# Hybrid attention/SSM encoder layer on eight cores: the modulation prologue and the SSM power tables are divided differently among TensorE, VectorE and GpSimd

## What was changed

- Prologue: w_ada is stored in another layout. Its scale half is multiplied with silu(c) on TensorE (64 matmuls of one column, the sum over rows kept in PSUM); the shift half is still accumulated by VectorE, over 1024 columns in place of 2048. The bias of u is a sum of 32 one-column matmuls of the raw weights with shift1 (before, VectorE accumulated a 512-column row and 4 matmuls reduced it). x of tile 0 is loaded ahead of w_ada, and its cast, Gram sum and 1/rms are made during the prologue. Of `small`, `ident_f` and `ones_f`, each has its own wait. All four steps of dve_par are in the prologue.
- W powers: VectorE, in tiles 1 to 4 (direction 0) and 6, 8, 10, 12 (direction 1), stored by SyncE's queue at tiles 5 and 13.
- X and Y: GpSimd, in 8 pieces of half the size, with buffers of their own, so that they wait for no W store.
- w_in's q, k, v rows: loaded and scaled in every second tile from 5 to 19; the bias matmuls are at tile 21.
- Look-ahead of Gram and sum of squares is 1 tile up to tile 5, then 2. Cosine/sine tables are requested one tile earlier.

```diff
 def sp_0(e):
-    for n in range(8):
-        if n >= 6:
-            e.wait_ge(s_acc, n - 5)
-        e.dma_start(out=wring[n % 6][:], in_=w_ada.ap()[n * 128:(n + 1) * 128, 0:2048]).then_inc(s_wr[n % 6], 16)
-    e.dma_start(out=wsu[:], ...)
-    for ti in range(2): ... xt[ti] ...
+    sp_0_x(e, 0)
+    for m in range(8):
+        e.dma_start(out=adas[m][:]..., in_=w_ada.ap()[m]).then_inc(s_wr[m // 4], 16)
+    for kc in range(8):
+        e.dma_start(out=adah[kc][:], in_=w_ada.ap()[8 + kc]).then_inc(s_wr[2 + kc // 2], 16)
+    for h in range(2):
+        e.dma_start(out=wsu[:, 4 * h:4 * h + 4, :], ...).then_inc(s_wu[h], 16)
+    sp_0_x(e, 1)
 def pe_0(e):
-    e.wait_ge(s_acc, 8)
-    for jj in range(2): ... 8 matmuls each of acc0 with ones_f ...
-    e.wait_ge(s_acu, 8)
-    for j in range(4): ... acu with ones_f ...
+    for m in range(8):
+        if m % 4 == 0:
+            e.wait_ge(s_wr[m // 4], 64)
+        for kc in range(8):
+            i = e.matmul(out=ps_vb[:, m:m + 1], lhsT=adas[m][:, kc, :], rhs=silu_c[:, kc:kc + 1], ...)
+        if m == 3:
+            pe_a_sum(e, 0)
+    i.then_inc(s_ppar, 1)
+    e.wait_ge(s_acc, 8)
+    for j in range(8): ... acc0 with ones_f ...
+    e.wait_ge(s_dv0, 3)
+    for kc in range(8):
+        if kc % 4 == 0:
+            e.wait_ge(s_wu[kc // 4], 16)
+        for j in range(4):
+            i = e.matmul(out=ps_b[:, 8 + j:9 + j], lhsT=wsu[:, kc, j * 128:(j + 1) * 128], rhs=modc[:, kc:kc + 1], ...)
     i.then_inc(s_wb, 1)
+def dve_w(e, dr, levs):      # the operations of pool_tab's W loop, for the levels given
+    ...
+WQ_T = tuple(range(5, 21, 2))
+W_T = {1: (0, (0, 1, 2)), 2: (0, (3, 4)), 3: (0, (5,)), 4: (0, (6,)),
+       6: (1, (0, 1, 2)), 8: (1, (3, 4)), 10: (1, (5,)), 12: (1, (6,))}
 def pool_tab(e):
     e.wait_ge(s_a32, 10)
-    e.wait_ge(s_ld0, 64)
-    e.wait_ge(s_wb, 1)
+    e.wait_ge(s_ld0, 48)
     e.wait_ge(s_sin, 3)
-    for dr in range(2):
-        ... memsets, 7 levels of W, two stores of Wt ...
     for src, neg, dst, kks in ((Bb, None, Xb_s, (16, 24)), (CT, CTn, Yb_s, (8, 32))):
-        for dr in range(2):
+        for qh in range(4):
...
 def dve_a_tile(e, ti):
-    if ti < 4:
-        dve_par(e, ti)
-    if 4 <= ti < 12:
-        dve_wq(e, ti - 4)
+    if ti in W_T:
+        dve_w(e, *W_T[ti])
+    if ti in WQ_T:
+        dve_wq(e, WQ_T.index(ti))
```

More of the change, by code:

```diff
@@ L66, in build @@
     consts = din("consts", [128, 1344])
-    w_ada = din("w_ada", [D, 2 * D])
+    w_ada = din("w_ada", [16, 128, D])
     waT = din("waT", [32, 128, 1024])
@@ L136, in build @@
         s_wr = [sem(f"s_wr{i}") for i in range(6)]
-        s_acu = sem("s_acu")
+        s_wv = sem("s_wv")
         s_wq = sem("s_wq")
-        s_wu = sem("s_wu")
+        s_wu = [sem(f"s_wu{i}") for i in range(2)]
+        s_sm = sem("s_sm")
         s_xt = [[sem(f"s_xt{i}{h}") for h in range(2)] for i in range(2)]
@@ L161, in build @@
         es.enter_context(pa)
-        win_b = sb("win_b", [128, 8, 2048], BF16, pa)
+        win_u = sb("win_u", [128, 8, 512], BF16, pa)
+        with ExitStack() as pw:
+            adas = [sb(f"adas{i}", [128, 8, 128], F32, pw) for i in range(6)]
+        win_q = sb("win_q", [128, 8, 1536], BF16, pa)
         xt = [sb(f"xt{i}", [128, 8, TA], F32, pa) for i in range(2)]
@@ L172, in build @@
         with ExitStack() as p0:
-            wring = [sb(f"wring{i}", [128, 2048], F32, p0) for i in range(3)]
+            gapx = sb("gapx", [128, 4096], F32, p0)
+            adas += [sb(f"adas{i}", [128, 8, 128], F32, p0) for i in range(6, 8)]
             wsu = sb("wsu", [128, 8, 512], F32, p0)
@@ L185, in build @@
             tb2 = sb("tb2", [128, 32, 16], F32, p0)
[L186 to L191, removed]
+            gap1 = sb("gap1", [128, (32768 - 4608 - 4 * (NCOLS + 96 + NK) - 384 - 3 * 5120 - 4096 - 1024 - 2 * 2048) // 4], F32, p0)
+            adah = [sb(f"adah{i}", [128, 1024], F32, p0) for i in range(8)]
+            acc0 = sb("acc0", [128, 1024], F32, p0)
             lrli = small[:, NCOLS:NCOLS + 96].rearrange("p (a q) -> p a q", a=3)
@@ L197, in build, with sp_0_x @@
             ps_vb = ps("ps_vb", [128, 512], F32, p0)
+        def sp_0_x(e, ti):
+            for h in range(2):
+                e.dma_start(out=xt[ti][:, 4 * h:4 * h + 4, :], in_=xothT.ap()[ti][:, 4 * h:4 * h + 4, :]).then_inc(s_xt[ti][h], 16)
         def sp_0(e):
-            for n in range(8):
-                if n >= 6:
-                    e.wait_ge(s_acc, n - 5)
-                e.dma_start(out=wring[n % 6][:], in_=w_ada.ap()[n * 128:(n + 1) * 128, 0:2048]).then_inc(s_wr[n % 6], 16)
[L204 to L207, removed]
+            sp_0_x(e, 0)
+            for m in range(8):
+                e.dma_start(out=adas[m][:].rearrange("p k n -> p (k n)"), in_=w_ada.ap()[m]).then_inc(s_wr[m // 4], 16)
+            for kc in range(8):
+                e.dma_start(out=adah[kc][:], in_=w_ada.ap()[8 + kc]).then_inc(s_wr[2 + kc // 2], 16)
+            for h in range(2):
+                e.dma_start(out=wsu[:, 4 * h:4 * h + 4, :],
+                            in_=bass.AP(w_in, 1536 + 4 * h * 128 * 2048, [[2048, 128], [128 * 2048, 4], [1, 512]])).then_inc(s_wu[h], 16)
+            sp_0_x(e, 1)
         def sp_p8(e):
@@ L211, in sp_p8, with sp_wst @@
             e.dma_start(out=P8_s.ap(), in_=P8[:].rearrange("p a q k -> p (a q k)")).then_inc(s_ld0, 16)
+        def sp_wst(e, dr):
+            e.wait_ge(s_wv, dr + 1)
+            for comp in range(2):
+                e.dma_start(out=W_s.ap()[:, comp, 16 * dr:16 * dr + 16, :], in_=Wt[:, comp, :, :]).then_inc(s_tab, 16)
         def sp_wq(e, n):
@@ L225, in pe_0 @@
         def pe_0(e):
-            e.wait_ge(s_ld0, 48)
-            e.wait_ge(s_acc, 8)
[L228 to L233, removed]
-            e.wait_ge(s_acu, 8)
-            for j in range(4):
-                i = e.matmul(out=ps_b[:, 8 + j:9 + j], lhsT=acu[:, j * 128:(j + 1) * 128], rhs=ones_f[:, 0:1],
-                             start=(j == 0), stop=(j == 3), skip_group_check=True)
+            e.wait_ge(s_th, 1)
+            for m in range(8):
+                if m % 4 == 0:
+                    e.wait_ge(s_wr[m // 4], 64)
+                for kc in range(8):
+                    i = e.matmul(out=ps_vb[:, m:m + 1], lhsT=adas[m][:, kc, :], rhs=silu_c[:, kc:kc + 1],
+                                 start=(m == 0 and kc == 0), stop=(m == 7 and kc == 7), skip_group_check=True)
+                if m == 3:
+                    pe_a_sum(e, 0)
+            i.then_inc(s_ppar, 1)
+            e.wait_ge(s_ld0, 32)
+            e.wait_ge(s_acc, 8)
+            for j in range(8):
+                i = e.matmul(out=ps_mb[:, j:j + 1], lhsT=acc0[:, j * 128:(j + 1) * 128], rhs=ones_f[:, 0:1],
+                             start=(j == 0), stop=(j == 7), skip_group_check=True)
+            i.then_inc(s_ppar, 1)
+            e.wait_ge(s_dv0, 3)
[3 more added lines that the diff above has]
+                for j in range(4):
+                    i = e.matmul(out=ps_b[:, 8 + j:9 + j], lhsT=wsu[:, kc, j * 128:(j + 1) * 128], rhs=modc[:, kc:kc + 1],
+                                 start=(kc == 0 and j == 0), stop=(kc == 7 and j == 3), skip_group_check=True)
             i.then_inc(s_wb, 1)
@@ L248, in act_0 @@
         def act_0(e):
-            e.dma_start(out=small[:], in_=smallT.ap()).then_inc(s_ld0, 16)
+            e.dma_start(out=small[:], in_=smallT.ap()).then_inc(s_sm, 16)
             e.dma_start(out=ident_f[:], in_=consts.ap()[:, 0:128]).then_inc(s_ld0, 16)
@@ L253, in act_0 @@
             e.dma_start(out=CT[:], in_=cT.ap()).then_inc(s_braw, 16)
-            e.wait_ge(s_ld0, 48)
+            e.wait_ge(s_sm, 16)
             e.activation(out=silu_c[:], in_=small[:, C_C:C_C + 8], func=AF.Silu).then_inc(s_th, 1)
             e.activation(out=th[:, 2, :], in_=lrli[:, 2, :], func=AF.Exp).then_inc(s_th, 1)
-            e.wait_ge(s_braw, 32)
-            e.activation(out=CTn[:], in_=CT[:], func=AF.Copy, scale=-1.0).then_inc(s_sin, 1)
+            act_a_cast(e, 0, 0)
+            act_a_cast(e, 0, 1)
             e.wait_ge(c_dv.sem, 3)
@@ L306, in dve_0 @@
             e.tensor_tensor(out=PwI[:], in0=tmpA[:], in1=tmpI[:], op=ALU.subtract).then_inc(s_ang, 1)
-            dve_0_acc(e, 1)
             e.wait_ge(s_ang, 1)
             c_dv.up(e.tensor_scalar(out=tmpA[:], in0=tmpA[:], scalar1=0.25, scalar2=None, op0=ALU.add))
-            dve_0_acc(e, 2)
             own()
             c_dv.up(e.tensor_copy(out=tmpI[:], in_=tmpA[:]))
-            dve_0_acc(e, 3)
             own()
             e.tensor_tensor(out=PwR[:], in0=tmpA[:], in1=tmpI[:], op=ALU.subtract).then_inc(s_ang, 1)
-            for kc in range(4, 8):
-                dve_0_acc(e, kc)
+            e.wait_ge(s_ld0, 32)
+            dve_a_mask(e, 0)
+            dve_par(e, 0)
+            dve_0_acc(e, 0)
+            dve_0_acc(e, 1)
             e.wait_ge(s_dv0, 1)
@@ L323, in dve_0 @@
```

(171 more changed lines are left out.)

68 lines of the change are left out of this document (37 added, 31 removed).

## What the kernel has to compute

```python
mod = silu(c) @ W_ada + b_ada          # shift1, scale1, gate1, shift2, scale2, gate2
h = rmsnorm(x, g1) * (1 + scale1) + shift1
q, k, v, u = split(h @ W_in)           # 4 x 512 columns
attn = dilated_attention(rope(q), rope(k), v)
for each direction (forward, backward) of each group of 16 channels:   # 32 groups, 64 states
    a = exp(lam * dt);  bb = ((a - 1) / lam) * b                       # complex
    s[t] = a * s[t-1] + bb @ u[t];  y[t] += real(c @ s[t])
ssm = glu(y + d_skip * u)
x = x + gate1 * ([rmsnorm(attn) | rmsnorm(ssm)] @ W_o)
x = x + gate2 * swiglu(rmsnorm(x, g2) * (1 + scale2) + shift2)
y = rmsnorm(x, final_g)
```

## Where the time went without the edit

| | |
|---|---|
| median of 3 runs | 2385.22 us |
| the profiled execution: its time | 2385.03 us |
| its span on the slowest core (7) | 2383.5 us (all cores: 2357.4 to 2383.5) |
| busy: TensorE / VectorE / ScalarE / GpSimd | 2040.7 / 1254.7 / 1034.2 / 831.8 us |
| DMA | 412.21 MB, mean 173 GB/s |

### Its profile

One profiled execution on the slowest core, in us unless ns is written; L12 is line 12 of the kernel. 1 busy time (PEld: TensorE's weight loads), 2 busy tenths in 40 slices (PEclk: granted clock), 3 DMA queues, 4 the chain that ended last, 5 costly groups with the idle time before them and its releaser, 6 DMA issues.

```text
span 2383.5 us, 38793 instructions; the slowest of 8 cores (2357.4 to 2383.5 us)
## 1 busy us (share of the span) xinstructions
PE 2040.7 (86%) x12178; PEld 1012.5 (42%) x12178; DVE 1254.7 (53%) x2132; ACT 1034.2 (43%) x1391; POOL 831.8 (35%) x1032
## 2 busy tenths in 40 slices
PE   1999948999976676575866999999999999999996
PEld 1555524444432344343542444444444444444442
DVE  5464357888878976677854324243432424343322
ACT  2676733433314477676633334233333434233311
POOL 0076890010316477887632112121121122121101
PEclk9999978999989998898887999999999999999998
DMA  8899874655786678884569545537272645624140
GB/s 281 259 317 310 297 238 158 197 175 173 219 233 204 180 176 176 196 171 112 143 168 201 151 100 177 142 109 199 67 192 71 208 111 167 152 98 148 58 149 35
DMA packets 244084, 412.21 MB, mean 173 GB/s; under 512 B 109136, under 2 KB 144208, under 8 KB 229616
## 3 DMA queue, kind: packets, MB, share of 16 engines
q1 hardware_dynamic: 218704, 307.08, 44.9%
q0 software_dynamic: 18992, 81.42, 12.1%
q10 hardware_dynamic: 6192, 21.22, 2.8%
HBM read 351.42 MB, written 88.08 MB: 184 GB/s over the span
## 4 chain that ended last, share of the span: by engine, by line
PE 58%; DVE 11%; issue 9%; POOL 8%; DMA 6%; ACT 4%; SPq 3%; DVEq 0%; ACTq 0%; POOLq 0%
PE ps_h L1904 26%; PE ps_h L1927 13%; PE ps_fr L1884 5%; PE pj_ps L747 4%; POOL t L591 3%; ACT pT L1182 2%; DVE t L938 2%; POOL XY L591 2%; DVE t L945 2%; DMA wam<-waT 2%; DVE pT L1218 2%; PE ps_acc L1161 1%; DMA W_s<-Wt 1%; PE ps_fr L1872 1%; PE ps_fr L1863 1%
## 5 line engine op out<-in xcount | busy, mean ns | idle before, releaser
L1904 PE MATMUL ps_h<-h2T,w 128*128 128x512 bf16 x2256 | 503.7, 381 | 5.1 <-ACT h2T L1999 4.7
L1826 POOL TENSOR_TENSOR sacc<-sacc,sqr 128x512 f32<-128x512 f32 x160 | 202.5, 1266 | 800.8 <-ACT sqr L1943 792.4
L1904 PEld LDWEIGHTS ps_h<-h2T,w 128*128 128x128 bf16 x2256 | 221.2, 98 | 282.3 <-issue 22.2
L2112 DVE TENSOR_TENSOR actT<-ps_h,silu 128x512 bf16<-128x512 f32 x176 | 121.7, 692 | 412.1 <-PE ps_h L1904 297.0
L1927 PE MATMUL ps_h<-actT,w_b 128*128 128x512 bf16 x1408 | 305.2, 379 | 0.0
L2017 ACT ACTIVATE silu<-ps_h 128x512 f32<-128x512 f32 x176 | 104.8, 596 | 382.2 <-PE ps_h L1904 381.9
L747 PE MATMUL pj_ps<-xn,win_b 128*128 128x512 bf16 x1088 | 252.0, 383 | 0.9 <-DVE vo L958 0.2
L1927 PEld LDWEIGHTS ps_h<-actT,w_b 128*128 128x128 bf16 x1408 | 137.8, 98 | 166.1
L1182 ACT ACTIVATE pT<-ps_s 128x1024 bf16<-128x1024 f32 x192 | 188.5, 1034 | 34.7 <-PE ps_s L1137 34.0
L1218 DVE TENSOR_TENSOR pT<-pT,maskT 128x1024 bf16<-128x1024 bf16 x192 | 145.8, 768 | 45.2 <-ACT pT L1182 40.6
L2134 DVE SCALAR_TENSOR_TENSOR xq<-ps_h,modc,xq 128x512 f32<-128x512 f32 x64 | 48.1, 751 | 222.3 <-PE ps_h L1927 222.3
(11 more groups left out here) (233 smaller groups left out, 3222.3 us busy)
## 6 DMA issues: line engine op xcount, KB each, us to landing
xt<-xothT SPq DMA_DIRECT2D x48, 1024.0 KB, 12.5
w<-w1b SPq DMA_DIRECT2D x141, 256.0 KB, 2.9
w<-w3b SPq DMA_DIRECT2D x141, 256.0 KB, 3.6
xt<-xaT SPq DMA_DIRECT2D x24, 1024.0 KB, 14.0
Uc<-Us SPq DMA_DIRECT2D x64, 256.0 KB, 4.0
xq<-xres POOLq DMA_DIRECT2D x8, 2048.0 KB, 10.9
y_out<-xq POOLq DMA_DIRECT2D x32, 512.0 KB, 6.2
wam<-waT ACTq DMA_DIRECT2D x30, 512.0 KB, 11.3
```

The lines of the kernel that those rows point to most:

```text
L1826: e.tensor_tensor(out=sacc[i % 2][:], in0=sacc[i % 2][:], in1=sqr[g % 2][:], op=ALU.add).then_inc(s_add, 1)
L1904: i = e.matmul(out=h_bank(tt, 2 * j + wi)[:], lhsT=w13[k % NW][:, wi, kc, :], rhs=h2T[:, kc, :], start=(kc == 0), stop=(kc == 7))
L2112: e.tensor_tensor(out=actT[:, j, :], in0=h_bank(tt, 2 * j + 1)[:], in1=silu[k % 2][:], op=ALU.mult).then_inc(s_act, 1)
```

## A guess before measuring

It took TensorE's start at tile 0 and the wait at tile 24 for GpSimd's tables as the bounds. Tile 24 61 us earlier, less some 3 us for DMA load, gave 58 us off 2385: 2327 us, range 2314 to 2346.

## Measured

New time over old: 1.0299, so slower.

The kernel after takes 2459.9 us (median), the kernel before 2386.8 us beside it: ratio 1.0299, 95% interval 1.0282 to 1.0316. The change costs 73 us where 58 us of gain were forecast.

What follows compares the result with a forecast made beforehand.

Steps and rivals of the forecast that it cites:

- W on VectorE takes about 45 us over eight tiles: Stage A: VectorE, with 22 us free in 60, takes over W work of about 45 us; a few microseconds leak out.
- Tile 0 begins 18 us earlier: Prologue: tile 0 begins at 56 us instead of 74, still bounded by the 12 MB that must land ahead of it.
- The shorter look-ahead: Early tiles of stage A: the prediction names no cost for it.
- The wait of 8 + 32 us at tile 24 goes: After tile 23: TensorE's idle 8.10 and 31.88 us vanish, as GpSimd's X and Y end near 175 us.
- The tiles go on at 10.1 us each: Tiles 0 to 23 keep 243 us, 10.1 us each; tile 24 begins at about 303 us, its work before from about 364.
- The rival named: Stage A: VectorE's W powers hold up the projections' banks, exposing 123 us: 2450 us; 1% for slower.

## Looking back

### Why the prediction was wrong

The main cause of the 73 us: VectorE now computes the W powers in tiles 1 to 4 while GpSimd computes the products X and Y, and VectorE's instructions wait for GpSimd's. W's products for one direction took 71.4 us there and 23.9 us in tiles 6 to 12, where GpSimd is idle; a product of 16 elements took 4.23 us in place of 0.20. VectorE works in the order of its program, so the Gram mask (its step ahead of 1/rms) and the scaling of the banks came late, TensorE idled 19.87 and 12.04 us for them, and tiles 0 to 4 took 114.7 us in place of 51.7 (mean of the cores). With GpSimd's work only moved behind W, by one added wait, they took 76.8 us, with W back on GpSimd 71.8 us, and with the look-ahead of the casts and Grams back at two tiles as well 60.1 us. So of these 63 us 38 are contention, 5 the volume of W on VectorE, 12 the shorter look-ahead, and 8 were not taken apart. The blocking is the largest term, but moving GpSimd's work alone gave back less of the whole kernel than of these tiles: 1.0231 times the time before in place of 1.0299.

The Trainium skill has this as a rule (SBUF — State Buffer, "SBUF: two separate sides" and "Who interferes with whom"): VectorE and GpSimd share a pair of SBUF ports under an exclusive lock that is held for a whole instruction, and a VectorE instruction with two SBUF inputs contends with a GpSimd instruction that reads SBUF. The trace agrees twice: W's products, with both inputs in SBUF, waited out one or two of GpSimd's 1.93 to 2.35 us instructions, and the bank scaling, with one input in PSUM, kept 0.68 us. The runs show that not only instructions with two large inputs are slowed: four scalings of w_in's u columns, each with one large input, in SBUF, took 7.11 us beside GpSimd and 1.67 us without.

Step by step:

- *W on VectorE takes about 45 us over eight tiles, in 22 us of free time per 60, so a few microseconds leak out.* This step failed. The size without contention was right (2 x 23.9 = 47.8 us), but both engines were priced as if alone. The trace before held the warning: on core 7 scalings of w_in in tiles 7 and 8 took 1.83 and 2.70 us in place of 1.01 while GpSimd made W.
- *Tile 0 begins 18 us earlier, half of VectorE's accumulation being gone.* This step failed too. It began 14.5 us later (first scaled bank at 89.1 against 74.6 us). The new one-column matmuls were not priced at all: the 64 of the scale half, on full-precision weights, take 27.5 us (128 instructions at 0.215 us), and the 32 of the u bias 13.8 us more. Nor was the order of VectorE's queue: it idled 17.12 us for the product, with six accumulations of the shift half behind it on which the next matmuls waited. With VectorE's wait for the product put last, the first bank came at 74.0 us and the kernel took 2445.4 us. There the scaled weights of u were ready at 58.1 us and TensorE was at the u bias until 70.3 us, so by the trace these matmuls take up what the other moves gained (no run took them away); the order in the queue costs the 15 us on top.
- *The shorter look-ahead.* The prediction took its cost as nothing. TensorE waits 3.2 us in each early tile for a cast that comes only after the previous 1/rms, and the Gram behind such a wait took 3.67 us in place of 1.95. Put back to two tiles it gave 9 us in tiles 0 to 4 with W on VectorE and 12 us without W there; the same edit also moved the requests for x ahead of the stores of u in four tiles, and the two were not separated.
- *The wait of 8 + 32 us at tile 24 goes.* It went: GpSimd ended at 189 us (175 forecast) and nothing waited for it. But its size was wrong in three ways. It was read on core 7, the slowest; in the mean of the eight cores the two idle times of TensorE were 10.3 and 19.6 us. The first of them lay inside tile 23 and was no wait for the tables: VectorE's mask stood behind its scaling of x for tile 24, which GpSimd's work had stretched (core 7 before, core 0 after):

```profile
313.46 10.53 DVE L887 TENSOR_TENSOR xn<-xb,rsb 128x2048 bf16<-128x2048 bf16 x2 [2.21 <-ACT rsb L794]
...
407.63 4.49 DVE L942 TENSOR_TENSOR xn<-xb,rsb 128x2048 bf16<-128x2048 bf16 x2 [2.21 <-ACT rsb L840]
```

  And part of the second stays, as the change from one kind of tile to the next: from the last scaled bank of tile 23 to the first rotated bank of tile 24 it took 24.4 us before, 12.0 after, and 9 to 12 in every variant. From the first bank of tile 22 on, where both idle times lie, the gain is 21.5 us (54.2 to 32.7), not 40.
- *The tiles go on at 10.1 us each, and tile 24 begins at about 303 us.* It began at 418 us on core 0. Tiles 5 to 23 look unchanged, 214.1 us before and 215.8 after, but the first number holds the stretched tile 23. Tiles 5 to 21 took 184.3 us before, 195.1 after and 190.9 to 205.1 in the other runs. These 10.8 us were forecast as at most a few, and why they were lost stays open.
- The rival named, W's products on VectorE holding up the projections' banks, is what happened in kind, and it had been given 1%. That its 2450 us lie near the 2459.9 us measured is luck. It added W's whole 123 us on GpSimd to a gain of 58; measured were 63 us in tiles 0 to 4, of which 43 are W's, a prologue 14.5 us longer where 18 less had been counted, and half of the gain at tile 24.

The sum of what was measured: +14.5 us ahead of tile 0, +63.0 in tiles 0 to 4, +10.8 in tiles 5 to 21, -21.5 from there to tile 24's first rotated bank, together 66.8 us of the 73.5 us by which the mean span grew. With GpSimd's products moved behind W, the wait for the scale product put last and the look-ahead back at two tiles, the kernel took 1.0027 times the time before (0.9996 to 1.0058). Even so the change gains nothing measurable: the 20 us that it wins from tile 22 to tile 24 go into tiles 0 to 4 (16 us, 8 of them W on VectorE) and tiles 5 to 21 (8.5 us).

### What to carry to other kernels

Before work is moved from GpSimd to VectorE to run beside what remains on GpSimd, look at where each instruction's inputs lie: many small VectorE products with both inputs in SBUF, next to a dense row of GpSimd products, can each cost a GpSimd instruction or two, and scalings from SBUF are slowed as well. Move them in time as well as in place, so that only one of the two engines is at such work. Where a product moves to TensorE, price each one-column matmul by a measured one (two instructions, 0.43 us here in the prologue) and look at which in-order queue will stand waiting for its result; and read the gain of a removed wait on all cores, against the same passage without the wait.

### What the runs showed of the hardware

- The blocking is lopsided when one engine issues densely. GpSimd's multiplications took 1.92 to 2.00 us beside W, one 2.37, against 1.92 to 1.95 where VectorE had no such work, while VectorE's products of 0.2 to 0.4 us took up to 4.55 us, longer than two of GpSimd's. With one long VectorE instruction it went the other way as well: in the run with GpSimd's work moved behind W, GpSimd's last subtraction took 4.47 us in place of 2.35 beside VectorE's scaling of x from SBUF.
- A one-column matmul on full-precision weights is recorded as two instructions, and their pace depends on when they run. In the kernel before, the same 16 instructions took 3.55 us in the prologue and 1.84 us in the middle of stage A, where the granted clock was 1.00 (core 7):

```profile
50.12 3.55 PE L231 MATMUL ps_mb<-ones_f,acc 128*128 128x1 f32 x16
...
212.05 1.84 PE L243 MATMUL ps_mb<-ones_f,acc 128*128 128x1 f32 x16
```

  So the scale product's 27.5 us in the prologue would be about 15 us at the later pace (an estimate, 128 times 0.115 us).
- A long row of such matmuls is followed by projections at the slow pace: the first 8 matmuls of tile 0 took up to 3.57 us in the kernel after, against 1.89 us in the kernel before, where Grams ran ahead of them. The clock recorded for the prologue does not tell this: in the window 72 to 86 us of the kernel after it was 0.50 on cores 0, 1 and 4 and 1.00 on the other five, and the u bias took 13.78 to 13.79 us on all eight. In the kernel before too it was 1.00 where the 16 instructions took 3.55 us.
- A short pause of TensorE costs twice. After 3.20 us of idle time the Gram's 32 matmuls took 3.67 us at a granted clock of 0.50 (1.2 GHz), against 1.95 us at 1.00 with no pause before them.
